# MLP pairs of a Strassen-like product: where sums are made, in PSUM, in accumulating loads, and on which engine

**Profiler page.** One profiled execution on the slowest core, in us unless ns is written; L12 is line 12 of the kernel. 1 busy time (PEld: TensorE's weight loads), 2 busy tenths in 40 slices (PEclk: granted clock), 3 DMA queues, 4 the chain that ended last, 5 costly groups with the idle time before them and its releaser, 6 DMA issues.

```text
span 675.0 us, 14063 instructions
## 1 busy us (share of the span) xinstructions
PE 665.1 (99%) x5515; PEld 641.0 (95%) x5515; DVE 428.8 (64%) x798; ACT 321.7 (48%) x640; POOL 409.4 (61%) x502
## 2 busy tenths in 40 slices
PE   8999999999999999999999999999999999999996
PEld 5999999999998689999999999999999999999995
DVE  7746656576663745769986674754937747546246
ACT  6767665777665523546444423325234243252122
POOL 4555233343364325314879987958959779688417
PEclk9999999999999999999999999999999999999998
DMA  6353231232439833311421412412214125125003
GB/s 237 116 181 108 90 95 50 77 103 79 141 104 322 290 101 123 94 33 45 175 94 63 134 62 75 170 65 96 93 63 156 38 73 174 63 95 157 1 1 133
DMA packets 34007, 73.66 MB, mean 109 GB/s; under 512 B 3989, under 2 KB 19381, under 8 KB 33943
## 3 DMA queue, kind: packets, MB, share of 16 engines
q1 hardware_dynamic: 26822, 68.88, 30.9%
q10 hardware_dynamic: 6864, 3.90, 2.0%
q0 software_dynamic: 256, 0.00, 0.0%
HBM read 67.16 MB, written 5.60 MB: 108 GB/s over the span
## 4 chain that ended last, share of the span: by engine, by line
PE 90%; DVE 3%; DMA 2%; ACT 2%; POOL 1%; issue 1%; SPq 0%; ACTq 0%; DVEq 0%
PE acc L1958 26%; PE acc L2357 21%; PE acc L2327 7%; PE s_bank L2386 3%; PE s_bank L2385 3%; PE s_bank L2384 3%; PE o_bank L2068 2%; PE acc L2386 2%; PE acc L2385 2%; PE acc L2384 2%; PE acc L2345 1%; PE acc L2344 1%; PE acc L2346 1%; DMA w_raw<-weights 1%; PE t_bank L2054 1%
## 5 line engine op out<-in xcount | busy, mean ns | idle before, releaser
L755 POOL TENSOR_TENSOR w_lo<-w_raw,w_hi 128x256 fp32r<-128x256 f32 x144 | 123.4, 889 | 153.9 <-ACT w_hi L862 153.9
L835 POOL TENSOR_TENSOR w_lo<-w_raw,w_hi 128x256 fp32r<-128x256 f32 x142 | 119.1, 874 | 33.0 <-ACT w_hi L1238 33.0
L1958 PE MATMUL acc<-h_hi,w_hi 128*128 128x288 f32 (+1 forms) x416 | 128.8, 310 | 0.9 <-DVE h_lo L1332 0.4
L1958 PE MATMUL acc<-h_lo,w_hi 128*128 128x288 f32 (+1 forms) x416 | 119.7, 288 | 0.0
L1958 PE MATMUL acc<-h_hi,w_lo 128*128 128x288 f32 (+1 forms) x416 | 119.6, 288 | 0.0
L1238 ACT ACTIVATE w_hi<-w_raw 128x512 fp32r<-128x512 f32 x71 | 43.9, 629 | 84.7 <-PE acc L2357 54.6
L1958 PEld LDWEIGHTS acc<-h_hi,w_hi 128*128 128x128 f32 x416 | 78.7, 189 | 3.2 <-DVE h_lo L1332 1.6
L2357 PE MATMUL acc<-m_hi,w_hi 128*128 128x256 f32 (+1 forms) x384 | 79.1, 287 | 0.0
L2357 PE MATMUL acc<-m_hi,w_lo 128*128 128x256 f32 (+1 forms) x384 | 79.1, 287 | 0.0
L2357 PE MATMUL acc<-m_lo,w_hi 128*128 128x256 f32 (+1 forms) x384 | 79.0, 287 | 0.0
L1958 PEld LDWEIGHTS acc<-h_lo,w_hi 128*128 128x128 f32 x416 | 78.7, 189 | 0.3
(11 more groups left out here) (398 smaller groups left out, 1858.8 us busy)
## 6 DMA issues: line engine op xcount, KB each, us to landing
w_raw<-weights SPq DMA_DIRECT2D x94, 512.0 KB, 3.5
k_t<-cache_k_a SPq DMA_DIRECT2D x16, 192.0 KB, 3.7
k_t<-cache_k_b SPq DMA_DIRECT2D x16, 192.0 KB, 3.9
v_pg<-cache_v_a SPq DMA_DIRECT2D x8, 192.0 KB, 4.0
v_pg<-cache_v_b SPq DMA_DIRECT2D x8, 192.0 KB, 4.3
k_t<-cache_v_b SPq DMA_DIRECT2D x8, 192.0 KB, 4.5
y_prompt<-y_n SPq DMA_DIRECT2D x6, 256.0 KB, 2.2
xin<-x_prompt SPq DMA_DIRECT2D x4, 256.0 KB, 3.7
```

Source lines behind the costliest of these rows:

```text
L755: op = pool.tensor_tensor(w_lo[:, slot, part], w_raw[:, stage, part], w_hi[:, slot, part].bitcast(F32), ALU.subtract)
L835: op = pool.tensor_tensor(lo[:, cols], src[:, cols], hi[:, cols].bitcast(F32), ALU.subtract)
L1958: mm = pe.matmul(out, w[:, slot, cols(k)], x[:, ks[k], halves(hf)], start=(fresh and k == 0 and pas == 0), stop=last)
```

**Timings so far.**

| | before |
|---|---|
| time of the two runs | 677.18 and 676.52 us |
| span of the profiled execution | 675.0 us |
| TensorE matmul, busy | 665.1 us (99%) |
| VectorE, busy | 428.8 us (64%) |
| ScalarE, busy | 321.7 us (48%) |
| GpSimd, busy | 409.4 us (61%) |
| granted TensorE clock, mean | 0.997 |
| share of TensorE in the chain that ended last | 90% |
| moved by DMA | 73.66 MB |

**Task.**

```python
h = layer_norm(DEEPNORM_ALPHA * h + mixed @ w_out, ln1_g, ln1_b)
f = jnp.square(jax.nn.relu(h @ w_ff1)) @ w_ff2
h = layer_norm(DEEPNORM_ALPHA * h + f, ln2_g, ln2_b)
```

**Patch.** The seven products of a pair now use three banks instead of seven places: products 0, 2, 4 and 6 accumulate in one bank, 1 and 5 in a second, 3 has the third. ScalarE copies a bank out (`kept`) before the next product adds to it; signs of some operands are turned so that the running sum is what is wanted. The weight sums are no longer made by VectorE: SyncE loads plain quarters (256 KB) and GpSimd issues a second transfer with `accum_op=ALU.add` onto them. Low weight parts alternate between VectorE and GpSimd.

```diff
 def up_product(n, q, i):
-    out = up_bank(PRODUCTS * (n % 2) + q)
+    out = up_bank(n, q)
     whi, wlo = part_at(i)
     for k in range(KT // 2):
         hi, lo = operand(q, k)
         w = slice(P * k, P * (k + 1))
-        pe.matmul(out, whi[:, w], hi, start=(k == 0), stop=False)
-        pe.matmul(out, whi[:, w], lo, start=False, stop=False)
-        mm = pe.matmul(out, wlo[:, w], hi, start=False, stop=(k == KT // 2 - 1))
+        pe.matmul(out, whi[:, w], hi, start=(k == 0 and q in (0, 1, 3)), stop=False, ...)
+        pe.matmul(out, whi[:, w], lo, start=False, stop=False, ...)
+        mm = pe.matmul(out, wlo[:, w], hi, start=False, stop=(k == KT // 2 - 1), ...)
...
+def up_bank(n, x):
+    banks = ((s_bank[0][:, 0:EVEN], s_bank[1][:, 0:EVEN], t_bank[:, 0:EVEN]),
+             (o_bank[:, 0:EVEN], acc[:, 2, 0:EVEN], acc[:, 3, 0:EVEN]))[n % 2]
+    return banks[(0, 1, 0, 2, 0, 1, 0)[x]]
...
+# TensorE, ahead of product x of pair n
+if x in (2, 4):
+    pe.wait_ge(up_kept, 4 * n + x // 2 * 2 - 1)
+if x == 6:
+    pe.wait_ge(up_added, 3 * n + 2)
...
+# ScalarE, after product x
+if x < 3:
+    act.activation(kept[:, p, x, :], up_bank(n, x), ACT.Copy).then_inc(up_kept, 1)
+if x == 6:
+    act.wait_ge(hid_lo_done, FG * STRASSEN + 2 * n)
+    act.activation(hid[:, 1, LEFT], up_bank(n, x), ACT.Relu, scale=-1.0).then_inc(up_kept, 1)
...
+# ScalarE, once, in the down stage ahead of the rounds
+for part in (h_hi, h_lo):
+    act.activation(part[:, KT // 2:KT, RIGHT], part[:, KT // 2:KT, RIGHT].bitcast(F32), ACT.Copy,
+                   scale=-1.0).then_inc(norm1_hi, 1)
...
+# GpSimd
+def add_block(it, x):
...
+    pool.wait_ge(*block_plain(it, x))
...
+    if x in (1, 4):
+        source = block_source(it, x, True)
+    else:
+        y = {2: 1, 5: 2}[x]
+        pool.wait_ge(*block_sem(it, y))
+        source = block_at(it, y)
+    pool.dma_start(block_at(it, x), source, accum_op=ALU.add).then_inc(summed, 16)
...
+for i in range(ALL_PARTS):
+    it, x = item_of(i)
+    if x == 1:
+        add_block(it + 1, 1)
+        add_block(it + 1, 4)
+    if x == 3:
+        add_block(it + 1, 2)
+    if not by_dve(i):
...
+    if x == 5:
+        add_block(it + 1, 5)
...
+# VectorE
+def part_rest(i):
+    if i >= ALL_PARTS or not by_dve(i):
+        return
+    hi, lo = part_at(i)
+    dve.wait_ge(part_hi, i + 1)
+    dve.tensor_tensor(lo, block_at(*item_of(i)), hi.bitcast(F32), ALU.subtract).then_inc(part_lo_dve, 1)
-def s_sums(n):
...
-def s_more(n):
```

More of the change, by code:

```diff
@@ L240, in hybrid_layer @@
         t_sum0 = sb("t_sum0", [P, KT // 2, EVEN], to=ff)
[L241 to L242 removed]
+        raw_a = sb("raw_a", [P, 4, PART], to=ff)
+        raw_b = sb("raw_b", [P, 4, PART], to=ff)
         head = ExitStack()
@@ L372, in hybrid_layer @@
         t_summed = sem("t_summed")
-        late_loaded = [sem(f"late_loaded{j}") for j in range(STAGE)]
-        s_summed = sem("s_summed")
-        part_hi, part_lo = sem("part_hi"), sem("part_lo")
+        part_hi, part_lo, part_lo_dve = sem("part_hi"), sem("part_lo"), sem("part_lo_dve")
+        block_loaded = [kp_loaded, vp_loaded]
+        sum_loaded = [sem(f"sum_loaded{j}") for j in range(4)]
         up_kept, up_added = sem("up_kept"), sem("up_added")
@@ L565, in part_from @@
-        def part_from(i):
-            t, x = divmod(i, PARTS)
-            first, second = slice(0, PART), slice(PART, 2 * PART)
[L569 to L587, removed]
+        ITEMS_FF = 3 * ROUNDS + 1
+        SUMS = (1, 2, 4, 5)
+        FREED_BY = ((0,), (1, 2), (2, 5), (3,), (4,), (5,), (6,), (6,))
+        def is_up(it):
+            return it % 3 < 2 and it < ITEMS_FF - 1
@@ new lines, in item_of, with first_part, block_at @@
+        def item_of(i):
+            t, y = divmod(i, PARTS)
+            if i >= LAST_PART:
+                return 3 * ROUNDS, y
+            if y < 2 * PRODUCTS:
+                return 3 * t + y // PRODUCTS, y % PRODUCTS
+            return 3 * t + 2, y - 2 * PRODUCTS
+        def first_part(it):
+            return PARTS * (it // 3) + PRODUCTS * (it % 3)
+        def block_at(it, x):
+            if it % 2 == 0:
+                return (raw_a if x < 4 else raw_c)[:, x % 4, :]
+            return raw_b[:, x, :] if x < 4 else w_raw[:, (x - 4) // 2, PART * (x % 2):PART * (x % 2 + 1)]
@@ new lines, in block_source @@
+        def block_source(it, x, summed=False):
+            first, second = slice(0, PART), slice(PART, 2 * PART)
+            if is_up(it):
+                u = FF0 + 3 * FG + 2 * FG * (it // 3) + 2 * (it % 3)
+                j, half = ({1: (1, second), 4: (1, first)}[x] if summed else
+                           ((0, first), (1, first), (0, first), (0, second), (0, first), (0, second), (1, second))[x])
+            else:
+                u = FF0 + 3 * FG + 2 * FG * (it // 3) + (FG if it < ITEMS_FF - 1 else 0)
+                j, half = x // 2, (first, second)[x % 2]
+            return weights[u + j][:, half]
@@ new lines, in block_plain, with block_sem, by_dve @@
+        def block_plain(it, x):
+            pages = 2 * PAGES if it % 2 else PAGES * (K_SLOT.count(x) + (x < 2))
+            used = sum(1 for k in range(it % 2, it, 2) if x < 7 or not is_up(k))
+            return block_loaded[it % 2][x], 16 * (pages + used + 1)
+        def block_sem(it, x):
+            if is_up(it) and x in SUMS:
+                return sum_loaded[SUMS.index(x)], 16 * sum(1 for k in range(it + 1) if is_up(k))
+            return block_plain(it, x)
+        def by_dve(i):
+            return item_of(i)[1] % 2 == 0
@@ L589, in hybrid_layer, with lo_count @@
+        def lo_count(i):
+            return (part_lo_dve if by_dve(i) else part_lo), sum(by_dve(k) == by_dve(i) for k in range(i + 1))
+        def up_bank(n, x):
+            banks = ((s_bank[0][:, 0:EVEN], s_bank[1][:, 0:EVEN], t_bank[:, 0:EVEN]),
+                     (o_bank[:, 0:EVEN], acc[:, 2, 0:EVEN], acc[:, 3, 0:EVEN]))[n % 2]
+            return banks[(0, 1, 0, 2, 0, 1, 0)[x]]
         LEFT, RIGHT = slice(0, EVEN), slice(EVEN, T)
@@ L612, in load_keys @@
                 y, b = divmod(n, NB)
+                if n >= len(K_SLOT):
+                    sp.wait_ge(kp_loaded[n - len(K_SLOT)], 16 * PAGES)
                 for pg in range(PAGES):
@@ L707, in segment, with load_block @@
                     sp.wait_ge(norm1_lo, 2 * KT)
-                    for v in range(2):
-                        load_part(v)
+                    for x in range(4):
+                        load_block(0, x)
                 for j in range(FG):
                     load_unit(c["unit"] + j, (FF0 + j) % STAGE, c["unit"] + (j - STAGE + 1))
+            def load_block(it, x):
+                sp.dma_start(block_at(it, x), block_source(it, x)).then_inc(block_loaded[it % 2][x], 16)
             def rounds():
[L714 to L723, removed]
+                sp.wait_ge(norm1_lo, 2 * KT + 3)
+                for x in range(4, 7):
+                    load_block(0, x)
+                for x in range(4):
+                    load_block(1, x)
+                sp.wait_ge(lo_done, FF0 + 3 * FG - 1)
+                for x in (4, 5):
+                    load_block(1, x)
+                sp.wait_ge(lo_done, FF0 + 3 * FG)
+                load_block(1, 6)
+                for it in range(2, ITEMS_FF):
+                    for x in (0, 1, 3, 4, 2, 5, 6, 7):
+                        if x == 7 and is_up(it):
+                            continue
+                        for y in (FREED_BY[x] if is_up(it - 2) else (x,)):
+                            sp.wait_ge(*lo_count(first_part(it - 2) + y))
+                        load_block(it, x)
             mlp(sp, segment, rounds)
@@ L826, in segment @@
                     lo_part((FF0 + j) % RING, (FF0 + j) % STAGE, c["unit"] + j)
+            def add_block(it, x):
+                if it >= ITEMS_FF or not is_up(it):
+                    return
+                pool.wait_ge(*block_plain(it, x))
+                summed, count = block_sem(it, x)
+                if count > 16:
+                    pool.wait_ge(summed, count - 16)
+                if x in (1, 4):
+                    source = block_source(it, x, True)
+                else:
+                    y = {2: 1, 5: 2}[x]
+                    pool.wait_ge(*block_sem(it, y))
+                    source = block_at(it, y)
+                pool.dma_start(block_at(it, x), source, accum_op=ALU.add).then_inc(summed, 16)
@@ L828, in rounds @@
             def rounds():
+                add_block(0, 1)
+                add_block(0, 2)
+                add_block(0, 4)
                 for i in range(ALL_PARTS):
[L830 to L835, removed]
@@ L836, in rounds @@
-                    op.then_inc(part_lo, 1)
+                    it, x = item_of(i)
[6 more added lines that the diff above has]
+                        hi, lo = part_at(i)
+                        src = block_at(it, x)
+                        pool.wait_ge(part_hi, i + 1)
+                        for a in range(0, PART, 2 * P):
```

(109 more changed lines are left out.)

86 lines of the change are left out of this document (22 added, 64 removed).

**After the run.** New time over old: 1.0366, so slower.

The change made the kernel slower: 701.37 us (median of 2 runs, 701.19 and 701.54) against 676.85 us, a ratio of 1.0366 with a 95% interval of 1.0335 to 1.0396.

What follows compares the result with a forecast made beforehand. TensorE was taken to bound the kernel, with only new waits able to move the time. The sum was 676.85 + 0 for removed work + about 0.3 = 677.1 us, no change, range 675.8 to 680.5 us.

Steps and rivals of the forecast that it cites:

- TensorE bounds the kernel and its matmuls stay the same: Whole kernel: TensorE is busy 665.1 of 675.0 us, and the change keeps the matmuls' number, shape and order.
- The 133 and 179 matmuls of the reading: Down stages around the 14 products: 133 matmuls in 16.63 us and 179 in 22.36 us, 125 ns each.
- nothing which the change removes could shorten the end: MLP rounds: removed VectorE sums, PSUM combinations and half of GpSimd's low parts lie beside TensorE's chain, worth 0 us.
- ScalarE's copy of a shared bank is always in time: Between products sharing a bank: copy of 0.40 us, behind at most one 0.62 us high part, fits in 1.51 us.
- a load and two chained sums take about 10.5 us and are hidden by a lead of 16.6 us: Weight loading: three landings of 3.5 us make 10.5 us, hidden by eleven part slots of 1.51 us, 16.6 us.
- up to 1 us once: In a down stage: ScalarE's two negations and the first sums may cost up to 1 us, one time.
- GpSimd has about 5 us free for issuing four sums: Seven products: with every second low part (1.42 us each) on VectorE, GpSimd has about 5 us for four issues.
- The strongest way to be slower: Slow accumulating loads make GpSimd deliver late; TensorE waits about 1.5 us in each of 12 pairs, 18 us, giving 695 us.
- A chance of 0.07: Whole kernel: the forecast's chance that the change makes it slower by over 2%.

Runs made afterwards that it cites:

- One kernel with this hold: Changed kernel with only the issue of the first pair's block 5 sum moved ahead of GpSimd's low parts: 699.03 us, 1.0354.

**Why the prediction was wrong.**

The prediction was 677.1 us, no change, with a range up to 680.5 us; the kernel took 701.4 us.

**The main cause.** The weight sums became accumulating transfers that GpSimd issues, and these cost all of the loss: without them, and with everything else of the change in place, the kernel took 676.97 us, 1.0005 of the time before. They cost in two ways. First, a VectorE operation that runs beside an issue of GpSimd and the low parts that GpSimd computes right behind it is held up, for up to 5.85 us instead of 0.68 us. With all low parts moved to VectorE, so that GpSimd issues and computes nothing in the rounds, no VectorE low part was stretched and the kernel took 686.13 us; that is 15.2 us of the 24.5. Second, the sums of the first two pairs land late and ScalarE waits for them ahead of copies that TensorE needs; that is nearly all of the rest, 9.5 us in the first of the six up stages (the stretches of 14 products, 21.1 us each before).

**That TensorE bounds the kernel and its matmuls stay the same** was right. 5515 matmuls ran before and after, and the last up stage, beside which no sum is issued, took 21.08 us as ever. (The 133 and 179 matmuls of the reading are the parts of two down stages that lie in its window; a whole one has 192 and takes 24.0 us, so the step of 125 ns is right.) It was also right that nothing which the change removes could shorten the end: GpSimd had 90 us less to do, and without the sums the time did not move.

**That ScalarE's copy of a shared bank is always in time** (0.40 us behind at most one high part of 0.62 us, against 1.51 us for a product) failed. The sum counted ScalarE's work and not its waits, and no more than one high part ahead of the copy. ScalarE makes high parts up to eleven products ahead, in order, and one of them waited 7.11 us for a late sum; the copy of product 0 stood behind it and behind six high parts, and TensorE stood still for 5.8 us over a weight that it needed only at product 5. Putting the copies ahead of those waits (with all low parts on VectorE) shortened the first up stage from 30.57 to 25.36 us and brought its granted clock from 0.89 back to 1.00.

**That a load and two chained sums take about 10.5 us and are hidden by a lead of 16.6 us** was mis-sized. Single loads of a quiet stretch were tripled, and the longest chain has three sums and not two: block 5 (the weights of product 5) is summed from block 2, and block 2 from block 1, which is a sum itself, each by a transfer of its own. For the first pair the three sums took 22.7 us from the first issue at 348.87 us to the last landing at 371.57 us. The first took 4.3 us to land, and the second, issued at 353.75 us, took 7.5 us, while ten plain loads were issued between 352.0 and 358.1 us. GpSimd got to the third issue only at 366.66 us, 5.4 us after the second sum was there, as it first waited in order for a load of the following pair until 364.4 us, issued that block's sum and computed a low part. The third sum took 4.9 us. Moving that one issue forward alone left the stage at 30.63 us, so this place in GpSimd's order is not the cause by itself; another late sum was waited for then. The term "up to 1 us once" for this start should have been 9.7 us.

**That GpSimd has about 5 us free for issuing four sums** was right as a size (an issue took 0.86 to 1.2 us) and failed in what it left out, the cost that an issue has for VectorE beside it. This is the failed step with the most behind it (15.2 of 24.5 us). The two-engine split of the low parts puts VectorE's and GpSimd's operations side by side, and a held VectorE operation delays what it does next: in a round's second pair that is the subtraction which frees the bank of products 4 and 6, so TensorE waited 9.4 us in four of the stages. Each of the three longest stops (5.5, 3.3 and 3.3 us) was followed by some microseconds at 1.2 GHz (granted clock 0.50 to 0.51 over 4.2, 3.4 and 3.4 us). It is not the load on DMA: when the same transfers were issued by SyncE, without the adding, all up stages took 21.1 us, the first with DMA busy for 0.75 of the time, and with the sums kept and all low parts on VectorE the second and third took 21.09 us with DMA busy for 0.76, against 0.69 and 0.70 in the slow ones of the changed kernel.

The SBUF page of the Trainium skill ("SBUF — State Buffer", section "Who interferes with whom") says that a VectorE operation with two SBUF inputs contends with a GpSimd operation that reads SBUF, under an exclusive lock. Its section "Summary: rules for kernel authors" adds that of two such operations the second to issue is blocked until the first is finished. The traces agree where GpSimd only computes: VectorE was stretched by at most 0.64 us before the change and 0.56 us without the sums, less than one GpSimd operation of 0.73 us. Where an issue of a transfer stands in GpSimd's row the measurement differs: VectorE's low part of 5.85 us was held through six GpSimd tensor operations, and not until the first was finished. The section "Who interferes with whom" also says that transfers do not contend with compute engines; the run with SyncE's issues agrees, with DMA busy for 0.75 of an up stage and the stage at 21.10 us instead of 21.09.

**The strongest way to be slower** was named with its sign and nearly its size (695 us by late sums), but as 1.5 us in each of twelve pairs, by late low parts of GpSimd. The waits lay elsewhere: one of 5.5 us for ScalarE in the first pair, and five of 1.3 to 3.3 us for VectorE in the second pair of a round. A chance of 0.07 was too low for the one new mechanism in the change, whose cost no row of before could show.

What stays open is why an issue makes VectorE lose its turn again and again; the runs show that issue and tensor operations on GpSimd are both needed, not how they act together. Nor was it tried whether a plain copy issued by GpSimd does the same as an accumulating one.

**What to carry to other kernels.**

Work moved from a compute engine into transfers issued by GpSimd is not free for VectorE: if GpSimd goes on to compute behind its issues, look for stretched VectorE operations, and try leaving GpSimd to issue only (here that alone took back 15.2 of 24.5 us). When products share a bank, the engine that copies it out must have no wait for anything late ahead of the copy in its order; count its waits, not only its work. Count how many transfers are chained, and price the landing of each at the moment when it is issued: at the start of the rounds, among ten plain loads, a sum took 7.5 to 8.6 us and not the 3.5 us of a quiet load.

**What the runs showed of the hardware.**

A 128x512 VectorE subtraction took 0.68 us alone, up to 1.24 us beside GpSimd's tensor operations, and up to 5.85 us when GpSimd also issued transfers among them; beside issues alone it stayed at 0.68 us. One kernel with this hold was also less steady: its four runs spanned 695.07 to 704.36 us, while four runs with GpSimd only issuing spanned 685.07 to 686.84 us (the two runs of the changed kernel itself lie 0.35 us apart). The eight accumulating transfers of 256 KB that GpSimd issued for the first two pairs landed in 4.3 to 8.6 us; the SBUF to SBUF ones among them took 4.6 to 7.5 us, and the same four issued by SyncE without the adding 2.3 to 2.7 us, at moments when fewer other transfers were under way.
